# Strassen-type up projection: first two pairs of a layer summed and split on VectorE, early GpSimd sums, mean of squares read from PSUM

## The chip, the core and the metric

The kernel runs on one core of a Trainium2 chip. The metric is the device time of one execution in microseconds (us). Before the change three runs took 1553.64, 1553.91 and 1557.93 us, median 1553.91. The five engines named below are TensorE (PE in the rows; PEld is its weight load), VectorE (DVE), ScalarE (ACT), GpSimd (POOL) and SyncE (SP, which issues nearly all loads).

## What is computed

One step of a two-layer decoder trunk for 512 prompt tokens and 64 sample tokens (576 together), width 1024. Each layer has a mixing part and then an MLP of width 4096:

```python
for layer in range(DEPTH):
    h = rms_norm(x, g_mix[layer])
    mix, rows = ...                       # attention beside a gating or convolution branch
    x = x + mix
    h = rms_norm(x, g_mlp[layer])
    x = x + jnp.square(jax.nn.relu(h @ w_up[layer])) @ w_down[layer]
y = rms_norm(x, g_final)
```

All is in fp32, and the change concerns `h @ w_up` and the root mean square in front of it. A product of two fp32 matrices is made of three passes of a reduced type (`F32R`): each operand is split into a high part (a rounded copy) and a low part (value minus high part), and high by high, high by low and low by high are summed in PSUM.

## The kernel before

**Tiling of the MLP.** The 4096 columns of the up projection are worked in 16 pairs of 256 columns per layer; m numbers them through both layers (`NPR` is 16, so m % NPR is the place in the layer). Four pairs make a group (`PPG`); after each group the down projection adds the group's share to X in eight units of 128 columns. A pair is one 2 x 2 block product done with seven products in place of eight (`product`, j = 0 to 6, L2054), each 12 matmuls of 128 x 288. Products 1, 2, 4 and 6 use sums of the raw weight blocks a11, a12, a21, a22, which lie in `RAW`: SA = a21 + a22 (weights of product 1), SB = SA - a11 (product 2), a11 - a21 written over a21 (product 4), and a12 - SB (product 6), which before the change is written over SA.

**Who does what for a pair.** GpSimd (`make_sums`) makes the four sums and, in `first_low` and `second_low`, the low parts of products 0 and 3 (L649, L654). ScalarE makes the seven high parts (`half_high`, L833). VectorE makes the low parts of products 1, 2, 4, 5 and 6 (`half_low`, L1326), seven sums of products out of PSUM (`ff_sum`, L1336), the ReLU with the norm's scale (`ff_relu`, L1343) and the low parts of the result (`ff_low`, L1349). Each engine has its order written by hand; they meet only through semaphores. `up_pairs` on ScalarE and VectorE holds that order: in the body of pair p the engine finishes pair p - 1, prepares pair p + 1 and sums pair p.

**What gates what.** GpSimd starts the sums of pair m only when VectorE has made all five low parts of pair m - 1 (`pool.wait_ge(S["sw_low"], 5 * m)`), since SA is used by the last of them. PE starts product 2 of a pair only when the fifth `ff_sum` of the pair before is done (that frees its PSUM bank). `load_pair` on SyncE fills one of two RAW buffers; it waits for the low parts of products 3 and 5 of the pair two before, and for that pair's sums.

**Around it.** In the last eight units of the mixing part (`lift_parts`, `evac_parts`) X is finished, squared, and split for the seven products; pair 0 of the layer is prepared there. Then `rms` sums the squares into PSUM with TensorE, `mean` turns that into a mean on VectorE (L1408), and `root` takes logarithm and exponential on ScalarE (L888, L890). The split weights of a down unit are made by `next_high` on ScalarE (L751) and `next_low` on VectorE (L1218, called "the cut" below), one unit ahead of their use.

Of the kernel before, what the change touches and what calls it, by code (L numbers as in the profile page):

```python
# [19 lines left out]
def trunk(nc, x_prompt, x_sample, cache_fox_k, cache_fox_v, cache_fox_logf, cache_sb_k, cache_sb_v, state_conv,  # L20
# [8 lines left out]
    P = 128  # L29
# [5 lines left out]
    DM = x_prompt.shape[2]  # L35
# [27 lines left out]
    with ctx:  # L63
# [214 lines left out]
        def low_ready(m, j):  # L278

            return ("pool_low", 2 * m + POOL_LOW[j]) if j in POOL_LOW else ("sw_low", 5 * m + DVE_LOW[j])  # L280
# [6 lines left out]
        def half_weights(m, j):  # L287

            raw = RAW[m % 2]
            return (raw[:, 0:KH, 0:P], SA[:], SB[:], raw[:, KH:KT, 0:P], raw[:, 0:KH, P:2 * P], raw[:, KH:KT, P:2 * P], SA[:])[j]  # L290
# [153 lines left out]
        ST_PART, ST_NTOP, ST_DTOP, ST_DSUM, ST_NSUM, ST_DREC, ST_TOTAL = 12, 16, 20, 24, 28, 32, 36  # L444
# [10 lines left out]
        def _(sp):  # L455
# [33 lines left out]
            for L in range(2):  # L489
# [77 lines left out]
                def load_pair(p):  # L567
# [7 lines left out]
                    else:  # L575
                        sp.wait_ge(S["sw_low"], 5 * (m - 2) + DVE_LOW[5])
                        sp.wait_ge(S["pool_low"], 2 * (m - 1))
# [32 lines left out]
        def _(pool):  # L610
# [45 lines left out]
            def make_sums(L):  # L656

                for m in range(NPR * L, NPR * (L + 1)):
                    a11, a12 = half_weights(m, 0), half_weights(m, 3)
                    a21, a22 = half_weights(m, 4), half_weights(m, 5)  # L660
                    pool.wait_ge(S[f"s_in{m % 2}"], 16 * (m // 2 + 1))
                    if m > 0:
                        pool.wait_ge(S["sw_low"], 5 * m)
                    g.tensor_tensor(SA[:], a21, a22, ALU.add).then_inc(S["s_set"], 1)  # L664
                    if m % NPR:
                        first_low(m)
# [60 lines left out]
        def _(act):  # L727
# [48 lines left out]
            def lift_parts(z):  # L776

                def body(g, i, u, more):
# [11 lines left out]
                    A(G2[:, k, 0:2, :], x, ACT.Copy, scale=gain).then_inc(S["norm_high"], 1)  # L790
                    if i < KT - 1:
# [121 lines left out]
            for L in range(2):  # L913
# [261 lines left out]
                for i in range(KT):  # L1175
# [7 lines left out]
                    lift_parts(1 + 2 * L)(G_OUT[L] + i, i, i % 2, "next" if 2 < i < KT - 1 else None)  # L1183
# [1408 lines left out]
```

## Time and profile before

| | us |
|---|---|
| median of three runs | 1553.91 |
| the profiled execution | 1554.0 |
| its span | 1552.4 |
| PE busy | 1462.0 (94%) |
| DVE busy | 935.8 (60%) |
| ACT busy | 611.1 (39%) |
| POOL busy | 365.0 (24%) |

The profiled execution is an ordinary one: 0.1 us off the median. Its granted TensorE clock is 0.984 of full speed over the span, and full in the stretches that the change touches. The MLP of the first layer runs from about 388 to 798 us, that of the second from about 1139 to 1541 us. A row of a timeline gives start, duration, engine, line, operation, what it writes and reads, a count, and in brackets how long the engine had been idle before it and what ended that. The records of consecutive matmuls overlap, so the start of one to the start of the next is their pace.

### The profile page before, as it was taken

Reading aid. Unit: us, or ns where it says so; the run is one execution under the profiler, and the core shown is the slowest. Engines: PE = TensorE matmul, PEld = TensorE weight load, DVE = VectorE, ACT = ScalarE, POOL = GpSimd, SP = SyncE. Lnnn points to the kernel's source line nnn. Section 1 sums busy time; section 2 is a strip of 40 time slices with the busy share of each in tenths; the row PEclk is TensorE's granted clock in tenths of the full one; section 3 lists DMA queues with packets and bytes.
Section 4 is the critical chain, followed back from the end, with each engine's and each line's share of the span. In section 5 each row is a group of like instructions: output and inputs, shape, how many; then the busy total and the mean of one; then the engine's idle time right before and its main releaser. Section 6 shows DMA issues by size and latency. Waiting matters only on the chain.

```text
span 1552.4 us, 30361 instructions
## 1 busy us (share of the span) xinstructions
PE 1462.0 (94%) x11646; PEld 1356.1 (87%) x11646; DVE 935.8 (60%) x1492; ACT 611.1 (39%) x998; POOL 365.0 (24%) x315
## 2 busy tenths in 40 slices
PE   6999998889999999999999899998998999999996
PEld 6998865569889999999999877776998999999996
DVE  5553564538873846738543366676698477484764
ACT  3211243425542524425321265665465243342442
POOL 4400100001642525424000100110145162251600
PEclk9999999989999999999999899998999999999998
DMA  7322567753322322321252456675232313223112
GB/s 180 100 72 55 164 197 233 235 159 96 108 83 81 109 68 85 92 82 55 69 164 83 134 145 189 198 222 165 84 109 82 109 55 95 91 86 108 42 55 75
DMA packets 207895, 179.17 MB, mean 115 GB/s; under 512 B 9428, under 2 KB 171800, under 8 KB 207770
## 3 DMA queue, kind: packets, MB, share of 16 engines
q1 hardware_dynamic: 204234, 172.29, 37.5%
q0 software_dynamic: 3536, 5.20, 1.1%
q8 instruction: 80, 1.31, 0.4%
q14 instruction: 45, 0.37, 0.1%
HBM read 170.20 MB, written 7.26 MB: 114 GB/s over the span
## 4 chain that ended last, share of the span: by engine, by line
PE 61%; DVE 16%; issue 6%; POOL 6%; ACT 5%; SPq 4%; DMA 1%; DVEq 0%; ACTq 0%; POOLq 0%
PE BP L1997 33%; DVE WSL L1326 4%; PE BP L2054 3%; PE BU L2350 3%; PE BP L2060 2%; PE BD L2054 2%; DVE WL L1218 2%; POOL WSL L649 2%; POOL SB L668 2%; PE BK L2223 2%; PE BP L2008 2%; PE BD L2329 2%; POOL SA L664 1%; PE BD L2303 1%; ACT WSH L833 1%
## 5 line engine op out<-in xcount | busy, mean ns | idle before, releaser
L751 ACT ACTIVATE WH<-WR 128x1024 fp32r<-128x1024 f32 x101 | 106.5, 1054 | 300.9 <-PE BP L1997 295.0
L1245 DVE TENSOR_TENSOR X<-BP,X 128x288 f32<-128x288 f32 (+1 forms) x156 | 63.9, 451 | 194.6 <-PE BP L1997 175.5
L1218 DVE TENSOR_TENSOR WL<-WR,WH 128x1024 fp32r<-128x1024 f32 x124 | 161.1, 1300 | 32.0 <-ACT WH L741 17.2
L664 POOL TENSOR_TENSOR SA<-RAW 128x512 f32<-128x512 f32 x32 | 50.2, 1569 | 537.3 <-DVE WSL L1326 340.6
L1997 PE MATMUL BP<-ffH,WH 128*128 128x288 f32 x768 | 164.9, 295 | 6.9 <-DVE WL L1218 6.9
L1997 PE MATMUL BP<-ffH,WL 128*128 128x288 f32 x768 | 163.8, 294 | 0.0
L1997 PE MATMUL BP<-ffL,WH 128*128 128x288 f32 x768 | 163.2, 293 | 0.0
L1997 PE MATMUL BP<-HH,WH 128*128 128x288 f32 x608 | 131.4, 298 | 2.9 <-DVE WL L1218 2.9
L1997 PE MATMUL BP<-HH,WL 128*128 128x288 f32 x608 | 130.0, 295 | 0.0
L1997 PE MATMUL BP<-HL,WH 128*128 128x288 f32 x608 | 129.9, 295 | 0.0
L1997 PEld LDWEIGHTS BP<-ffH,WH 128*128 128x128 f32 x768 | 122.4, 188 | 8.4 <-issue 8.3
L1997 PEld LDWEIGHTS BP<-ffL,WH 128*128 128x128 f32 x768 | 122.7, 188 | 0.0
L1997 PEld LDWEIGHTS BP<-ffH,WL 128*128 128x128 f32 x768 | 122.4, 187 | 0.0
L1997 PEld LDWEIGHTS BP<-HH,WH 128*128 128x128 f32 x608 | 97.6, 189 | 4.1 <-DVE WL L1218 3.8
L1997 PEld LDWEIGHTS BP<-HH,WL 128*128 128x128 f32 x608 | 97.8, 188 | 0.0
L1997 PEld LDWEIGHTS BP<-HL,WH 128*128 128x128 f32 x608 | 97.8, 188 | 0.0
L961 ACT ACTIVATE KTB<-BK 128x512 f32<-128x512 f32 x80 | 47.8, 597 | 102.4 <-PE BK L2223 102.3
L833 ACT ACTIVATE WSH<-RAW 128x512 fp32r<-128x512 f32 x128 | 76.4, 621 | 12.4 <-PE BP L2054 10.8
L2223 PEld LDWEIGHTS BK<-ident,KR 128*128 128x128 f32 x384 | 43.0, 142 | 42.8 <-issue 35.9
L1326 DVE TENSOR_TENSOR WSL<-SA,WSH 128x512 fp32r<-128x512 f32 x64 | 65.3, 1020 | 16.5 <-ACT WSH L833 15.3
L2223 PE MATMUL BK<-ident,KR 128*128 128x128 f32 x384 | 61.2, 282 | 14.3 <-ACT KTB L961 8.2
L649 POOL TENSOR_TENSOR WSL<-RAW,WSH 128x512 fp32r<-128x512 f32 x32 | 50.6, 1582 | 91.7 <-ACT WSH L833 91.7
(437 smaller groups left out, 3903.6 us busy)
## 6 DMA issues: line engine op xcount, KB each, us to landing
RAW<-in_w_up_dram SPq DMA_DIRECT2D x32, 1024.0 KB, 5.4
WR<-in_w_down_dram SPq DMA_DIRECT2D x64, 512.0 KB, 3.9
KR<-in_cache_fox_k_dram SPq DMA_DIRECT2D x64, 256.0 KB, 3.0
KR<-in_cache_sb_k_dram SPq DMA_DIRECT2D x64, 256.0 KB, 2.9
VR<-in_cache_fox_v_dram SPq DMA_DIRECT2D x60, 256.0 KB, 3.1
VR<-in_cache_sb_v_dram SPq DMA_DIRECT2D x60, 256.0 KB, 3.2
WR<-in_w_in_odd_dram SPq DMA_DIRECT2D x24, 512.0 KB, 4.0
WR<-in_w_in_even_dram SPq DMA_DIRECT2D x20, 512.0 KB, 4.0
```

Source lines behind the costliest of these rows:

```text
L649: g.tensor_tensor(WSL[0][:], half_weights(m, 0), WSH[0][:].bitcast(F32), ALU.subtract).then_inc(S["pool_low"], 1)
L664: g.tensor_tensor(SA[:], a21, a22, ALU.add).then_inc(S["s_set"], 1)
L751: A(WH[1 - u][:], WR[1 - u][:], ACT.Copy).then_inc(S["w_high"], 1)
L833: A(WSH[j][:], half_weights(m, j), ACT.Copy).then_inc(S["sw_high"], 1)
L961: A(KTB[:, n // 4 % 2, :, n % 4 * P:(n % 4 + 1) * P], page_bank(L, n).rearrange("p (c k) -> p c k", c=CT), ACT.Copy).then_inc(S["kt_act"], 1)
L1218: V.tensor_tensor(WL[u][:], WR[u][:], WH[u][:].bitcast(F32), ALU.subtract).then_inc(S["w_low"], 1)
L1245: last = V.tensor_tensor(x, B[(2 * u if bank is None else bank) + h][:, 0:TH], x, ALU.add)
L1326: V.tensor_tensor(WSL[j][:], half_weights(m, j), WSH[j][:].bitcast(F32), ALU.subtract).then_inc(S["sw_low"], 1)
L1997: last = M(B[b + h][:, 0:TH], w[w0][:, k, :], x[:, k, h * TH:(h + 1) * TH], start=(k == 0 and n == 0), stop=(k == KT - 1 and n == 2))
L2054: last = M(bank[:, 0:TH], w[j][:, k, :], x[:, kk, e, :], start=(k == 0 and n == 0), stop=(k == KH - 1 and n == 2))
L2223: last = TR(page_bank(L, n)[:, c * P:(c + 1) * P], KR[:, n % 4, c * P:(c + 1) * P], ident[:])
L2350: last = M(BU[:, 0:TH], w[u][:, k, :], x[:, k, h * TH:(h + 1) * TH], start=(k == 0 and n == 0), stop=(k == KT - 1 and n == 2))
```

## The change

It has five parts.

1. In pairs 0 and 1 of each layer, VectorE makes the low parts of products 0 and 3 too. In pair 0 GpSimd keeps three sums and VectorE makes the fourth; in pair 1 VectorE makes all four (`make_sum`).
2. The fourth sum is written over a12 in RAW and no more over SA, in every pair. So GpSimd may start the sums of pair m when VectorE has made the low part of product 2 of pair m - 1, and `load_pair` has to wait for the low part of product 6. GpSimd's order in a pair becomes three sums, low part 0, low part 3, fourth sum.
3. ScalarE reads the sum of squares from PSUM (logarithm with scale 1/1024 and the epsilon as bias) in place of VectorE's `mean`.
4. In the last units of the output projection the cuts of units 6 and 7 are made in the middle of the body before, no more at the head of their own.
5. At the start of the down projection of groups 0 to 2, the weights of the third unit are cut ahead of the high and low parts of the next pair, where they stood between them.

```diff
         def low_ready(m, j):
-            return ("pool_low", 2 * m + POOL_LOW[j]) if j in POOL_LOW else ("sw_low", 5 * m + DVE_LOW[j])
+            lead = 2 * (m // NPR) + min(m % NPR, 2)
+            if m % NPR < 2:
+                return "sw_low", 5 * m + 2 * lead + j + 1
+            return ("pool_low", 2 * (m - lead) + POOL_LOW[j]) if j in POOL_LOW else ("sw_low", 5 * m + 2 * lead + DVE_LOW[j])
...
-            return (raw[:, 0:KH, 0:P], SA[:], SB[:], raw[:, KH:KT, 0:P], raw[:, 0:KH, P:2 * P], raw[:, KH:KT, P:2 * P], SA[:])[j]
+            return (raw[:, 0:KH, 0:P], SA[:], SB[:], raw[:, KH:KT, 0:P], raw[:, 0:KH, P:2 * P], raw[:, KH:KT, P:2 * P], raw[:, KH:KT, 0:P])[j]
...
                     else:
-                        sp.wait_ge(S["sw_low"], 5 * (m - 2) + DVE_LOW[5])
-                        sp.wait_ge(S["pool_low"], 2 * (m - 1))
+                        for j in (3, 6):
+                            sp.wait_ge(S[low_ready(m - 2, j)[0]], low_ready(m - 2, j)[1])
                         sp.wait_ge(S["s_set"], 4 * (m - 1))
...
                 for m in range(NPR * L, NPR * (L + 1)):
+                    if m % NPR == 1:
+                        continue
...
-                    if m > 0:
-                        pool.wait_ge(S["sw_low"], 5 * m)
+                    if m % NPR:
+                        pool.wait_ge(S["s_set"], 4 * m)
+                        pool.wait_ge(S["sw_low"], low_ready(m - 1, 2)[1])
                     g.tensor_tensor(SA[:], a21, a22, ALU.add).then_inc(S["s_set"], 1)
-                    if m % NPR:
-                        first_low(m)
                     pool.wait_ge(S["s_set"], 4 * m + 1)
                     g.tensor_tensor(SB[:], SA[:], a11, ALU.subtract).then_inc(S["s_set"], 1)
                     g.tensor_tensor(a21, a11, a21, ALU.subtract).then_inc(S["s_set"], 1)
                     if m % NPR == 0:
-                        first_low(m)
-                        second_low(m)
+                        continue
+                    first_low(m)
+                    second_low(m)
                     pool.wait_ge(S["s_set"], 4 * m + 2)
-                    pool.wait_ge(S["sw_low"], 5 * m + DVE_LOW[1])
-                    g.tensor_tensor(SA[:], a12, SB[:], ALU.subtract).then_inc(S["s_set"], 1)
-                    if m % NPR:
-                        second_low(m)
+                    pool.wait_ge(S["pool_low"], low_ready(m, 3)[1])
+                    g.tensor_tensor(a12, a12, SB[:], ALU.subtract).then_inc(S["s_set"], 1)
...
                 r = R1 if z == 2 else R
-                act.wait_ge(S["rms_mean"], z + 1)
-                A(r[:], r[:], ACT.Ln).then_inc(S["rms_ln"], 1)
-                act.wait_ge(S["rms_ln"], z + 1)
+                if z % 2:
+                    act.wait_ge(S["rms_sum"], z + 1)
+                    for bank, b0, t0, n in rms_parts(z):
+                        last = A(r[:, t0:t0 + n], B[bank][:, b0:b0 + n], ACT.Ln, scale=1.0 / DM, bias=stat(ST_EPS))
+                    last.then_inc(S["rms_ln"], 1)
+                    act.wait_ge(S["rms_ln"], z + 1)
+                    act.sem_inc(S["rms_mean"], 1)
...
                     if grp < FG - 1:
                         m = NPR * L + PPG * (grp + 1)
-                        for j in range(3):
-                            half_high(m, j)
                         only_high(g + 1, 1, 1, "next")
-                        for j in range(3, 6):
+                        for j in range(6):
                             half_high(m, j)
...
                     low(0)
                     low(1)
+                    half_low(m, 3)
                     low(2)
+                    make_sum(m, 3)
                     add_square(z, i)
...
                     if p == 0:
                         half_low(m, 6)
-                        mean(1 + 2 * L)
                         ff_sum(m, 0)
+                        make_sum(m + 1, 0)
                         ff_sum(m, 1)
+                        half_low(m + 1, 0)
+                        make_sum(m + 1, 1)
                         ff_sum(m, 2)
                         ff_sum(m, 3)
                         half_low(m + 1, 1)
                         ff_sum(m, 4)
                         ff_sum(m, 5)
                         half_low(m + 1, 2)
+                        make_sum(m + 1, 2)
+                        half_low(m + 1, 3)
                         dve.wait_ge(S["rms_scale"], 2 + 2 * L)
                         ff_relu(m, 1)
                         half_low(m + 1, 4)
+                        make_sum(m + 1, 3)
                         half_low(m + 1, 5)
...
                     if i == KT - 1:
-                        half_low(NPR * L, 1)
+                        for j in range(2):
+                            half_low(NPR * L, j)
...
                         evac_add(g, 0, 0, None)
+                        next_low(g + 1, 1, "next")
                         half_low(m, 1)
                         half_low(m, 2)
-                        evac_add(g + 1, 1, 1, "next")
+                        evac_add(g + 1, 1, 1, None)
                         half_low(m, 4)
                         half_low(m, 5)
```

## Rows read from the trace of the kernel before

**Rows 1.** The page: span, and busy time of each engine.

```profile
span 1552.4 us, 30361 instructions
...
PE 1462.0 (94%) x11646; PEld 1356.1 (87%) x11646; DVE 935.8 (60%) x1492; ACT 611.1 (39%) x998; POOL 365.0 (24%) x315
```

**Rows 2.** Stretches: first group, then second group (us, PE, PEld, DVE, ACT, POOL, clock).

```profile
376.00:456.00 80.00, 72.96 (x529) 70.43 (x528) 69.58 (x99) 46.05 (x76) 41.77 (x27) 1.00 0.31 93
456.00:553.00 97.00, 95.67 (x720) 95.20 (x721) 60.92 (x89) 36.36 (x56) 37.07 (x25) 1.00 0.29 87
```

**Rows 3.** Timeline of PE in the first layer's MLP: matmuls behind an idle stretch.

```profile
407.62 0.37 PE L2054 MATMUL BK<-K2H,WSH 128*128 128x288 f32 x1 [1.08 <-POOL WSL L654]
419.19 0.40 PE L2054 MATMUL BD<-K2H,WSH 128*128 128x288 f32 x1 [1.67 <-DVE SQS L1336]
432.76 0.40 PE L2054 MATMUL BP<-K2H,WSH 128*128 128x288 f32 x1 [1.66 <-DVE TMP L1336]
448.95 0.54 PE L2008 MATMUL BP<-ffH,WH 128*128 128x288 f32 x2 [0.23 <-DVE ffL L1349]
454.36 0.43 PE L2008 MATMUL BP<-ffH,WL 128*128 128x288 f32 x2
455.91 0.52 PE L1997 MATMUL BP<-ffH,WH 128*128 128x288 f32 x2 [1.12 <-DVE WL L1218]
530.96 0.40 PE L2054 MATMUL BP<-K2H,WSH 128*128 128x288 f32 x1 [0.21 <-DVE TMP L1336]
```

**Rows 4.** Timeline of POOL: one whole pair, and the next one's first sum.

```profile
410.52 1.68 POOL L664 TENSOR_TENSOR SA<-RAW 128x512 f32<-128x512 f32 x1 [3.05 <-DVE WSL L1326]
412.16 1.81 POOL L649 TENSOR_TENSOR WSL<-RAW,WSH 128x512 fp32r<-128x512 f32 x1
413.93 1.75 POOL L668 TENSOR_TENSOR SB<-SA,RAW 128x512 f32<-128x512 f32 x1
...
418.57 1.28 POOL L654 TENSOR_TENSOR WSL<-RAW,WSH 128x512 fp32r<-128x512 f32 x1
424.06 1.71 POOL L664 TENSOR_TENSOR SA<-RAW 128x512 f32<-128x512 f32 x1 [4.21 <-DVE WSL L1326]
```

**Rows 5.** Timeline of DVE: the same operations beside GpSimd and alone.

```profile
409.69 0.68 DVE L1326 TENSOR_TENSOR WSL<-SA,WSH 128x512 fp32r<-128x512 f32 x1
...
412.90 1.62 DVE L1326 TENSOR_TENSOR WSL<-SA,WSH 128x512 fp32r<-128x512 f32 x1
414.44 0.44 DVE L1336 TENSOR_TENSOR SQS<-SQS,BD 128x288 f32<-128x288 f32 x1
416.38 1.11 DVE L1326 TENSOR_TENSOR WSL<-SB,WSH 128x512 fp32r<-128x512 f32 x1 [1.50 <-ACT WSH L833]
...
418.69 0.45 DVE L1336 TENSOR_TENSOR SQS<-SQS,BD 128x288 f32<-128x288 f32 x1
...
423.23 0.68 DVE L1326 TENSOR_TENSOR WSL<-SA,WSH 128x512 fp32r<-128x512 f32 x1
```

**Rows 6.** Timeline of DVE at the start of the first down projection.

```profile
450.06 0.82 DVE L1245 TENSOR_TENSOR X<-BP,X 128x288 f32<-128x288 f32 x2 [1.16 <-PE BP L2008]
...
453.46 2.31 DVE L1218 TENSOR_TENSOR WL<-WR,WH 128x1024 fp32r<-128x1024 f32 x1
...
457.99 1.22 DVE L1218 TENSOR_TENSOR WL<-WR,WH 128x1024 fp32r<-128x1024 f32 x1
```

**Rows 7.** Timeline of ACT: PSUM read, the logarithm, high parts.

```profile
393.08 0.39 ACT L840 ACTIVATE TMP<-BD 128x288 f32<-128x288 f32 x1
...
398.81 0.69 ACT L888 ACTIVATE R<-R 128x576 f32<-128x576 f32 x1 [1.35 <-DVE R L1408]
```

**Rows 8.** Timeline of the SP queue: loads of pairs 4 and 5.

```profile
422.19 0.37 SPq L579 DMA_DIRECT2D RAW<-in_w_up_dram  x1
436.90 0.37 SPq L579 DMA_DIRECT2D RAW<-in_w_up_dram  x1
```

**Rows 9.** The page, DMA issues: KB of one and us to landing.

```profile
RAW<-in_w_up_dram SPq DMA_DIRECT2D x32, 1024.0 KB, 5.4
```

More of the change, by code:

```diff
@@ L443, in trunk @@
         ST_TOP, ST_SUM, ST_REC = 0, 4, 8
-        ST_PART, ST_NTOP, ST_DTOP, ST_DSUM, ST_NSUM, ST_DREC, ST_TOTAL = 12, 16, 20, 24, 28, 32, 36
+        ST_PART, ST_NTOP, ST_DTOP, ST_DSUM, ST_NSUM, ST_DREC, ST_TOTAL, ST_EPS = 12, 16, 20, 24, 28, 32, 36, 93
         def stat(col, n=1):
@@ L790, in body @@
                     A(G2[:, k, 0:2, :], x, ACT.Copy, scale=gain).then_inc(S["norm_high"], 1)
+                    if i < KT - 2:
+                        next_high(g + 1, 1 - u, "next")
                     if i < KT - 1:
@@ L886, in root @@
                 r = R1 if z == 2 else R
-                act.wait_ge(S["rms_mean"], z + 1)
-                A(r[:], r[:], ACT.Ln).then_inc(S["rms_ln"], 1)
-                act.wait_ge(S["rms_ln"], z + 1)
+                if z % 2:
[5 more added lines that the diff above has]
+                    act.sem_inc(S["rms_mean"], 1)
+                else:
+                    act.wait_ge(S["rms_mean"], z + 1)
+                    A(r[:], r[:], ACT.Ln).then_inc(S["rms_ln"], 1)
+                    act.wait_ge(S["rms_ln"], z + 1)
                 A(r[:], r[:], ACT.Exp, scale=-0.5).then_inc(S["rms_scale"], 1)
@@ L1182, in _ @@
                             half_high(NPR * L, j)
-                    lift_parts(1 + 2 * L)(G_OUT[L] + i, i, i % 2, "next" if 2 < i < KT - 1 else None)
+                    lift_parts(1 + 2 * L)(G_OUT[L] + i, i, i % 2, "next" if 2 < i < KH + 1 else None)
                 g = G_MLP[L]
@@ L1299, in body @@
                     V.tensor_tensor(G2[:, k, 4, :], G2[:, k, 2, :], G2[:, k, 0, :], ALU.subtract).then_inc(S["t_set"], 1)
+                    if i < KT - 2:
+                        next_low(g + 1, 1 - u, "next")
                     if i < KT - 1:
@@ L1321, in evac_parts, with make_sum @@
                 return body
+            def make_sum(m, i):
+                a11, a12 = half_weights(m, 0), half_weights(m, 3)
+                a21, a22 = half_weights(m, 4), half_weights(m, 5)
+                if i == 0:
+                    dve.wait_ge(S[f"s_in{m % 2}"], 16 * (m // 2 + 1))
+                elif i == 1:
+                    dve.wait_ge(S["s_set"], 4 * m + 1)
+                elif i == 3:
+                    dve.wait_ge(S["s_set"], 4 * m + 3)
+                    dve.wait_ge(S["sw_low"], low_ready(m, 3)[1])
+                out, x, y, op = [(SA[:], a21, a22, ALU.add), (SB[:], SA[:], a11, ALU.subtract),
+                                 (a21, a11, a21, ALU.subtract), (a12, a12, SB[:], ALU.subtract)][i]
+                V.tensor_tensor(out, x, y, op).then_inc(S["s_set"], 1)
             def half_low(m, j):
@@ L1935, in _ @@
                     dve.sem_inc(S["evac_dve"], n_side[1])
+                V.memset(stat(ST_EPS), EPS)
                 V.memset(SQS[:], 0.0).then_inc(S["sqs_zeroed"], 1)
@@ L1944, in _ @@
                     if i == KT - 1:
-                        half_low(NPR * L, 1)
-                    evac_parts(1 + 2 * L)(G_OUT[L] + i, i, i % 2, "next" if 2 < i < KT - 1 else None, bank=4 if i == 2 else None)
+                        for j in range(2):
+                            half_low(NPR * L, j)
+                    evac_parts(1 + 2 * L)(G_OUT[L] + i, i, i % 2, "next" if 2 < i < KH + 1 else None, bank=4 if i == 2 else None)
                 g = G_MLP[L]
```

## The prediction

> **What bounds the kernel now.** I read the busy times first: PE is busy 1462.0 of 1552.4 us [rows 1], so the change can win only PE's idle time in the MLPs. The windows place it. The first group of a layer, with its lead-in, leaves PE 80.00 - 72.96 = 7.0 us idle; a later group only 97.00 - 95.67 = 1.3 us [rows 2]. Then I went to PE's timeline and asked what ended each wait [rows 3]. The pace is one matmul per 0.132 us (the two matmuls at 454.36 give the next at 454.62), so a product takes 1.587 us and a pair 11.1 us; a gap costs the idle time in the row plus some 0.15 us. In the first group PE waits for GpSimd's low part at 407.62, for VectorE's sums at 419.19 and 432.76, and for the low part of the MLP's values at 448.95. In each later group two waits are left: about 0.36 us at product 2 of its last pair (530.96), and 1.29 us for the cut of the third down unit (455.91). The second is found before groups 1 to 3 of both layers, six times.
>
> What makes VectorE late is an idle wait inside a loop of two engines: VectorE stands 1.50 us at 416.38 [rows 5], because SB is finished by GpSimd only at 413.93 + 1.75 = 415.68 [rows 4], because GpSimd began this pair at 410.52, when VectorE had made its last low part (409.69 + 0.68). GpSimd itself waited 3.05 and 4.21 us. The loop turns once per 424.06 - 410.52 = 13.5 us, more than PE's 11.1.
>
> **How the two engines share.** A VectorE operation on two SBUF tiles of 512 columns takes 0.68 us alone and 1.62 beside GpSimd; a GpSimd operation takes 1.28 alone and 1.75 to 1.81 beside VectorE; a VectorE sum out of PSUM takes 0.44 in either case [rows 4, 5]. The starts and ends fit a turn-taking: the operation that comes second waits for the first to end, then the other goes. 412.90 + 1.62 = 414.52 is 0.59 after GpSimd's operation of 412.16 ended at 413.97. So while both have work, each turn is one operation of each and takes 413.93 - 412.16 = 1.77 us, and every GpSimd operation that meets a VectorE one costs VectorE up to 1.2 us. All steps below are worked with this: 1.22 us for GpSimd's hold, 0.55 to 0.6 for VectorE's, 0.37 for a PSUM sum behind another, 1.72 from the end of low part 2 to the end of the fifth sum (416.38 + 1.11 = 417.49 to 418.69 + 0.45 = 419.14).
>
> The Trainium skill ("SBUF — State Buffer", section "SBUF: two separate sides") states that VectorE with two SBUF inputs and GpSimd share a port pair as an exclusive lock for a whole instruction. By that rule taken strictly a turn would be 1.28 + 0.68 = 1.96 us; the row says 1.77, and the row is used. With 1.96 and some 28 turns more on VectorE's path than before, the sum below would be 5 us higher.
>
> **Part 1, head of the layer.** Removed: two GpSimd low parts and one sum of pair 0, two low parts and four sums of pair 1, and VectorE's mean (two PSUM operations, 2 x 0.37). Added on VectorE: four low parts and five sums, 9 x 0.61 = 5.5 us. That looks like a loss on a full engine, but GpSimd is then silent there. Walking the order through, pair 0 is prepared 0.5 us sooner, PE waits about 0.5 us once at product 3 in place of twice at product 2, and pair 1 starts 0.8 us earlier than before. Its wait at 407.62 goes, and it ends near 411.9 in place of 414.0.
>
> **Part 1 and 2, pair 2.** Here the win is lost again. GpSimd may not start pair 2 before VectorE's fourth sum of pair 1, about 406.1, and now makes three sums ahead of low part 0. Four operations at 1.77 us from there (the first waits 0.5 us for VectorE) end at 413.3, so PE starts pair 2 0.6 us earlier than before and not 2. All six GpSimd operations run without a pause until 417 and interleave with six of VectorE's; low part 2 is done at 417.5 and the fifth sum at 419.15. Before it was 419.14 [rows 5]. The idle 1.50 us is gone, and the turns took its place.
>
> **Pair 3 and the first down units.** Product 2 starts at 430.9, 1.9 us earlier than 432.76. But by then GpSimd has the gate and the weights for pair 4 (the load waits for low part 6, one to two us later than part 5 [rows 8], and lands 5.4 us on [rows 9], near 430.3) and makes its three early sums between 432 and 438, exactly while VectorE does the cut, low part 4, ReLU and low part 5 of pair 3. Three turns cost 3 us: product 5 waits till 438.3, where it ran at 437.5 before. The MLP values come later by as much, and the first down unit ends 0.7 us later than before (450.55 for 449.85). So the first group costs +0.7 per layer.
>
> **Part 5, start of the down projection.** The cut goes ahead: ScalarE's high part is made 0.2 us after the unit ends, the cut is done 2.4 us after it, and PE needs it after 4.76 us. The wait of 1.29 us goes. What is late next is the cut of the fourth unit. Between them VectorE has low parts 1, 2, 4, 5 and GpSimd low parts 0 and 3, the fourth sum, and now two early sums of the following pair: five turns of 1.77 us from 2.45 us on, then the cut itself, 1.1. That ends 11.9 us after the unit's end, and PE is there at 4.76 + 6.35 = 11.1. New wait 0.87 us, net -0.42, three times per layer. Its bounds: 0 (the cut gets its turn before GpSimd's second sum; alone it takes 1.22 [rows 6]) and 1.9 (one more turn).
>
> **Groups 1 to 3.** GpSimd enters with three sums done, so the first pairs run freely. From 9.6 us after the group's start its operations run back to back again. At two points GpSimd's low part 3 and VectorE's low part 1 come within 0.05 us of each other, and each decides 1.2 us. Walked through, product 2 of the last pair waits 1.25, 0.45 or 0 us (0.36 before), and the three early sums of the next group then delay the ReLU. The first down unit ends 1.7, 1.0, 0.9 or 0.25 us later than before over the four outcomes; I take 0.9 (one tie each way) for groups 1 and 2. In group 3 no early sums follow, and the same outcome wins the 0.36: -0.35.
>
> **Part 3 and 4.** ScalarE reads two PSUM banks, 2 x 0.39, where one logarithm took 0.69 after VectorE's 0.81 [rows 7]. The scale comes 2.5 us earlier, and nobody waits for it: the ReLU sits behind other work, and PE's product 6, which waits for the bank, comes 2 us after it. Without that cover it is worth at most the 1.35 us that ScalarE idled, per layer. The earlier cuts of units 6 and 7 lie in bodies whose end waits for PE; 0 either way, at worst one cut, 1.2 us. Setting the epsilon is one small operation in VectorE's idle time. These are at nothing.
>
> **Sum.** Per layer: +0.7 - 3 x 0.42 + 2 x 0.9 - 0.35 = +0.9. Two layers: +1.8 us on the profiled execution's 1554.0 us, 1555.8. That execution is 0.1 us above the median of 1553.9, so I predict 1556.
>
> **Rivals.**
> - Faster: the early sums don't hurt. If the turns fall so that VectorE wins the ties and the fourth unit's cut isn't late, the layer has +0.7 - 3 x 1.29 + 2 x 0.25 - 0.35 = -3.0, both -6: 1548. If in addition the waits in the first group go (407.62, 419.19, 432.76: some 4.5 us per layer), 1539. For: VectorE's idle 1.50 and GpSimd's 4.21 us are really removed. Against: the loop already holds 6 x 1.28 + 9 x 0.65 us of shared-tile work in 13.5 us.
> - Slower: GpSimd's early sums take VectorE's turns. If GpSimd wins each tie, the layer has +0.7 - 1.26 + 2 x 1.7 + 0.9 = +3.7: 1561.5. It decides at the last pair of a group, at products 2 to 5, as soon as three early sums meet low parts 4 and 5. For: 1.62 in place of 0.68 in the rows. Against: PE had almost 2 us of cover at product 5 in later groups.
> - The change doesn't take effect in later groups: the load of the next pair, which now waits for low part 6, lands too late for early sums. Then groups 1 to 3 keep their 0.36 and lose 1.29 three times per layer, with no new wait: 1554 + 1.4 - 7.7 = 1547.5. Against: two buffers, and 5.4 us to land against 10 or more of slack, except pair 6.
>
> **How the numbers follow.** Forecast (within 1551 to 1559) 0.5; slower rival 0.25; the two faster ones 0.25. The range has 1548 below and 1562 above. About 0.3%, 4.7 us, is what a measurement of this kernel can tell from no change: faster than 1549.2 0.25, slower than 1558.6 0.25, between 0.5.
>
> **What would show it.** Right: VectorE's wait for SB at L1326 gone; GpSimd's sums of pair 5 during the down units; PE's wait for the cut at the third down unit gone and one near 0.9 us at the fourth; PE still waiting 2 to 3 us at product 2 of pair 2; low parts 4 and 5 of the last pairs at 1.6 us. Wrong: no wait at the fourth unit, or VectorE's L1326 operations mostly at 0.7 us.

## The result, and the profile after

The changed kernel took 1550.85 us, the median of 20 runs (1547.88 to 1555.15); the kernel before, run beside it, took 1555.64 us (20 runs, 1552.23 to 1560.47). The ratio is 0.997, 95% interval 0.9961 to 0.9979: 4.7 us faster (3.3 to 6.1). I had forecast a loss of 2 us, so the sign was wrong. The predicted time, 1556.0, was 5.1 us too high. The measured one lies inside the whole range of 1548 to 1562, on the side of the faster rival, and 0.15 us below the 1551 to 1559 that I gave the forecast itself. The profiled execution took 1551.75 us. Its page:

```profile
span 1550.1 us, 30360 instructions
PE 1459.6 (94%) x11646; PEld 1354.6 (87%) x11646; DVE 978.9 (63%) x1508; ACT 610.3 (39%) x1000; POOL 352.4 (23%) x297
```

VectorE is busy 43 us more than in [rows 1]. Nearly all of it comes with the early sums (the three sums that GpSimd now makes for a pair while VectorE is still busy with the pair before): a run below takes only these back and has VectorE busy for 937.2 us, 1.4 more than before. The time is spent in operations that take longer beside GpSimd. The stretches of rows 2 again, and then the whole MLP of each layer, from the first product to the last down unit:

```profile
376.00:456.00 80.00, 73.90 (x537) 71.41 (x535) 73.12 (x106) 44.55 (x76) 27.38 (x17) 1.00 0.31 94
456.00:553.00 97.00, 96.32 (x727) 95.85 (x726) 67.58 (x89) 36.55 (x57) 39.96 (x25) 1.00 0.30 89
...
389.19:783.72 394.53, 385.77 (x2881) 381.55 (x2880) 283.94 (x384) 156.80 (x245) 138.11 (x84) 1.00 0.29 86
...
1137.80:1534.42 396.62, 388.58 (x2911) 384.82 (x2909) 279.72 (x386) 155.76 (x244) 137.54 (x84) 1.00 0.27 80
```

The same two MLPs, and the stretch between them, in the kernel before:

```profile
388.12:783.31 395.19, 385.32 (x2880) 381.59 (x2879) 260.82 (x379) 157.01 (x244) 142.50 (x92) 1.00 0.29 86
783.31:1138.92 355.61, 333.20 (x2876) 290.37 (x2875) 203.03 (x312) 169.57 (x269) 31.37 (x25) 0.97 0.50 150
1138.92:1536.87 397.95, 388.35 (x2908) 384.79 (x2909) 259.25 (x381) 156.16 (x243) 142.43 (x92) 1.00 0.27 80
```

These two lengths, 395.19 + 397.95 = 793.14 us before and 394.53 + 396.62 = 791.15 after, are the best ruler of this case. TensorE's clock is full in them, and a copy of a kernel repeats their sum to 1.3 us or better, while whole executions of one kernel differ by 7 to 8 us. (TensorE ends the first MLP of the kernel before at 784 us; the 798 given ahead of the prediction is too late.)

TensorE's waits in the first layer of the kernel after:

```profile
414.40 0.37 PE L2092 MATMUL BP<-K1H,WSH 128*128 128x288 f32 x1 [1.07 <-POOL WSL L652]
416.71 0.38 PE L2092 MATMUL BP<-K1H,WSH 128*128 128x288 f32 x1 [0.48 <-DVE WSL L1356]
419.97 0.40 PE L2092 MATMUL BD<-K2H,WSH 128*128 128x288 f32 x1 [1.42 <-DVE SQS L1366]
431.83 0.40 PE L2092 MATMUL BP<-K2H,WSH 128*128 128x288 f32 x1 [0.48 <-DVE TMP L1366]
439.06 0.37 PE L2092 MATMUL BK<-K2H,WSH 128*128 128x288 f32 x1 [1.62 <-DVE WSL L1356]
...
463.13 0.53 PE L2035 MATMUL BP<-ffH,WH 128*128 128x288 f32 x2 [0.49 <-DVE WL L1229]
...
725.55 0.40 PE L2092 MATMUL BP<-K2H,WSH 128*128 128x288 f32 x1 [0.71 <-DVE TMP L1366]
```

Against [rows 3]: the wait of 1.08 at 407.62 is gone, that of 1.67 at 419.19 became 0.48 and 1.42 in pair 2, with 1.07 ahead of them at the pair's first product, and 1.66 at 432.76 became 0.48 at product 2 and 1.62 at product 5. The cut of the third down unit is no longer waited for (1.12 at 455.91 before). The cut of the fourth is, 0.49 us at 463.13. The grouped waits of TensorE say it for all six group changes. Before (waited for: us in total, times, longest):

```profile
PE BP L1997 <- DVE WL L1218: 9.7, 9, 1.2
```

and after:

```profile
PE BP L2035 <- DVE WL L1229: 5.7, 9, 1.2
```

Three of the nine waits in either line lie outside the MLPs and stay; the other six are those at the third unit before and at the fourth after.

The cause in the first group is in GpSimd's timeline. It makes the three sums of pair 2, both low parts and the fourth sum without a pause, at 1.7 us each:

```profile
407.40 1.63 POOL L670 TENSOR_TENSOR SA<-RAW 128x512 f32<-128x512 f32 x1 [41.06 <-DVE RAW L1351]
409.12 1.69 POOL L672 TENSOR_TENSOR SB<-SA,RAW 128x512 f32<-128x512 f32 x1
...
412.47 1.79 POOL L652 TENSOR_TENSOR WSL<-RAW,WSH 128x512 fp32r<-128x512 f32 x1
414.21 1.81 POOL L657 TENSOR_TENSOR WSL<-RAW,WSH 128x512 fp32r<-128x512 f32 x1
416.16 1.55 POOL L680 TENSOR_TENSOR RAW<-RAW,SB 128x512 f32<-128x512 f32 x1
```

VectorE beside it takes 1.78 and 1.41 us for low parts that take 0.68 alone. In pair 3 it meets the early sums of pair 4 and takes as long for low part 4 (433.70) and low part 5 (437.16), and 1.37 us for the ReLU (435.87), which takes 0.76 where GpSimd is silent:

```profile
414.79 1.78 DVE L1356 TENSOR_TENSOR WSL<-SA,WSH 128x512 fp32r<-128x512 f32 x1
...
416.85 1.41 DVE L1356 TENSOR_TENSOR WSL<-SB,WSH 128x512 fp32r<-128x512 f32 x1
...
433.70 1.77 DVE L1356 TENSOR_TENSOR WSL<-RAW,WSH 128x512 fp32r<-128x512 f32 x1
...
435.87 1.37 DVE L1373 SCALAR_TENSOR_TENSOR TMP<-TMP,R 128x576 f32<-128x576 f32 x1
437.16 1.75 DVE L1356 TENSOR_TENSOR WSL<-RAW,WSH 128x512 fp32r<-128x512 f32 x1
```

So VectorE's idle 1.50 us for SB [rows 5] is gone and the turns stand in its place, as forecast.

### The profile page after: what moved, and what is told of

Read it like the earlier page. It is cut to its first block, busy times and chain, and to the rows that moved or that the text cites. A ratio compares the mean times of both kernels' runs of the same rounds, so it can differ in the third digit from the quotient of the medians.

```text
span 1550.1 us, 30360 instructions
## 1 busy us (share of the span) xinstructions
PE 1459.6 (94%) x11646; PEld 1354.6 (87%) x11646; DVE 978.9 (63%) x1508; ACT 610.3 (39%) x1000; POOL 352.4 (23%) x297
## 4 chain that ended last, share of the span: by engine, by line
PE 65%; DVE 18%; issue 6%; ACT 5%; SPq 4%; DMA 1%; DVEq 0%; POOL 0%; ACTq 0%
PE BP L2035 32%; DVE WSL L1356 5%; PE BP L2092 5%; PE BD L2092 4%; PE BU L2388 3%; PE BP L2098 2%; DVE WL L1229 2%; PE BK L2261 2%; PE BP L2046 2%; PE BU L2092 2%; PE BK L2092 2%; PE BD L2367 2%; PE BD L2341 1%; DVE PP L1691 1%; ACT WH L754 1%
## 5 line engine op out<-in xcount | busy, mean ns | idle before, releaser
L838 ACT ACTIVATE WSH<-RAW 128x512 fp32r<-128x512 f32 x160 | 96.3, 624 | 67.4 <-PE BP L2092 28.6
L1356 DVE TENSOR_TENSOR WSL<-RAW,WSH 128x512 fp32r<-128x512 f32 x104 | 121.8, 1176 | 0.4 <-ACT WSH L838 0.4
```

The source lines that it names most:

```text
L838: A(WSH[j][:], half_weights(m, j), ACT.Copy).then_inc(S["sw_high"], 1)
L1356: V.tensor_tensor(WSL[j][:], half_weights(m, j), WSH[j][:].bitcast(F32), ALU.subtract).then_inc(S["sw_low"], 1)
```

## The experiments

**The theory (T):** the time follows from the turns of GpSimd and VectorE (where both have operations on SBUF tiles ready, one of each goes at a time). The early sums win nothing by themselves, they cost turns at the end of each group and at the fourth down unit, and part 5 wins the gain by the third unit's wait. **A first rival:** the early sums bring the gain, because GpSimd no longer makes VectorE wait. **A second:** the gain is in parts 3 and 4 (the mean, the cuts of the mixing part) or in code that the change didn't touch. All MLP times below are sums over both layers, in us, from the same kind of row as above.

**The two kernels once more.** Unchanged copies, to see how far one trace can be trusted.

> The changed kernel once more, for a second trace and an own ratio. Theory T: where two engines' operations meet they take turns, and the outcome is fixed except for near ties; so the MLP stretches last 394.5 and 396.6 us again, each within 1.2 us (one tie), which is 2.0 us less in sum than before, and the fourth down unit waits 0.66 us. Then the ratio is 0.9987 and the 4.8 us between the medians of 20 runs must be partly outside the MLPs. Rival R: the whole 4.8 us is in the MLPs and the one trace was an unlucky one; then these stretches are some 3 us shorter in sum here.

> The kernel before, a second trace. T: its MLP stretches are 395.2 and 398.0 us again within 0.3 us, since nothing in them is a near tie, while the stretch between the MLPs (355.6 us in the first trace, 349.7 to 355.9 in the others) differs by some us with the landing times of the cache pages. Rival: the MLP stretches themselves differ by 2 us or more from one execution to the next.

The copy of the kernel after took 1550.48 us (12 runs), ratio 0.998 (0.9968 to 0.9992), with MLPs of 393.20 + 396.68 = 789.88. The copy of the kernel before took 1557.78 us in its single run, with MLPs of 395.31 + 397.99 = 793.30. So before is 793.2, and after 790 to 791. What moves the kernel after is the last group of layer 0. In the first trace of it the weights land later: GpSimd's first sum of the last pair starts at 711.85 behind a DMA, and TensorE then waits 0.71 us at 725.55. First trace, GpSimd and then VectorE:

```profile
711.85 1.76 POOL L670 TENSOR_TENSOR SA<-RAW 128x512 f32<-128x512 f32 x1 [1.68 <-DMA RAW<-in_w_up_dram]
...
721.10 1.77 DVE L1356 TENSOR_TENSOR WSL<-SA,WSH 128x512 fp32r<-128x512 f32 x1
```

The copy:

```profile
710.92 1.50 POOL L670 TENSOR_TENSOR SA<-RAW 128x512 f32<-128x512 f32 x1 [0.77 <-DMA RAW<-in_w_up_dram]
...
719.49 0.68 DVE L1356 TENSOR_TENSOR WSL<-SA,WSH 128x512 fp32r<-128x512 f32 x1
```

A load 0.9 us later turned a low part of 0.68 us into one of 1.77. From the third down unit to the next down projection this group took 84.58 us in the one trace and 83.29 in the other; before it took 83.07.

**Part 5 alone**, on the kernel before:

```diff
-                        for j in range(3):
-                            half_high(m, j)
                         only_high(g + 1, 1, 1, "next")
-                        for j in range(3, 6):
+                        for j in range(6):
                             half_high(m, j)
...
                         evac_add(g, 0, 0, None)
+                        next_low(g + 1, 1, "next")
                         half_low(m, 1)
                         half_low(m, 2)
-                        evac_add(g + 1, 1, 1, "next")
+                        evac_add(g + 1, 1, 1, None)
```

> The kernel before with part 5 alone (the third down unit's cut ahead of the next pair's parts). T: the wait of 1.29 us at the third unit goes, and one of 0.7 to 0.9 us comes at the fourth, since GpSimd still has five operations there that take turns with VectorE; net -0.4 to -0.6 six times, 2.5 to 3.8 us faster than before, all waits of the up pairs as before. Rival A: the wait at the fourth unit comes only from the early sums of the changed kernel; then it is absent here and this kernel is 7.7 us faster than before.

It took 1550.42 us (12 runs), ratio 0.9979 (0.9967 to 0.9992), with MLPs of 790.04: as much as the whole change wins. The third unit's wait is gone, and TensorE waits at the fourth instead:

```profile
465.84 0.53 PE L1996 MATMUL BP<-ffH,WH 128*128 128x288 f32 x2 [0.64 <-DVE WL L1216]
```

Six times 1.29 less 0.80 (the idle 0.64 and the lead to the next matmul) makes 2.9 us; the stretches say 3.2. So part 5 alone is enough for a gain of this size. Is it also needed?

**The change without part 5**, the same lines the other way round on the kernel after:

> The changed kernel without part 5: at the start of a down projection the old order (high and low parts 1 and 2 of the next pair ahead of the cut). T (turns): with the early sums made, ScalarE no longer waits for SB there and GpSimd is free when VectorE makes low parts 1 and 2, so the cut is done before the third unit needs it even in the old order, and with fewer operations left to take turns the fourth unit's wait goes as well: the two MLP stretches together are 4 us shorter than the changed kernel's (785.9 for 789.9), 7 us shorter than before. Rival B: part 5 carries the whole gain and parts 1 to 4 nothing; then the 1.29 us wait is back six times and the stretches are as before, 793 us.

1546.93 us (6 runs), ratio 0.9946 (0.9928 to 0.9964), with MLPs of 785.43. The expectation, which walked this order through, had 785.9; the prediction had not walked it. With the early sums in place, part 5 costs 4.5 to 5.7 us, though by itself it wins 3. The answer stands in the first microseconds of the down projection. With part 5, ScalarE makes the unit's high part (1.06 us) ahead of the pair's, so GpSimd gets its first high part late and starts together with VectorE. From there each turn is contended. VectorE of the kernel after:

```profile
453.87 1.79 DVE L1356 TENSOR_TENSOR WSL<-SA,WSH 128x512 fp32r<-128x512 f32 x1
455.58 1.78 DVE L1356 TENSOR_TENSOR WSL<-SB,WSH 128x512 fp32r<-128x512 f32 x1
...
460.70 2.31 DVE L1229 TENSOR_TENSOR WL<-WR,WH 128x1024 fp32r<-128x1024 f32 x1
```

Without part 5 (here everything lies 2.4 us later in the span) GpSimd makes low part 0 before VectorE comes, and then waits 1.71 us for the high part of product 3. GpSimd:

```profile
452.61 1.34 POOL L652 TENSOR_TENSOR WSL<-RAW,WSH 128x512 fp32r<-128x512 f32 x1 [11.86 <-ACT WSH L838]
455.67 1.46 POOL L657 TENSOR_TENSOR WSL<-RAW,WSH 128x512 fp32r<-128x512 f32 x1 [1.71 <-ACT WSH L838]
```

and in that pause VectorE makes low parts 1 and 2 at 0.68 us each:

```profile
454.69 0.68 DVE L1358 TENSOR_TENSOR WSL<-SA,WSH 128x512 fp32r<-128x512 f32 x1
455.29 0.68 DVE L1358 TENSOR_TENSOR WSL<-SB,WSH 128x512 fp32r<-128x512 f32 x1
455.89 2.32 DVE L1231 TENSOR_TENSOR WL<-WR,WH 128x1024 fp32r<-128x1024 f32 x1
```

The cut ends at 458.2 and the third unit starts at 458.52, with no idle time before it; nor does the fourth unit wait. In the kernel before, the same two low parts took 1.04 and 1.55 us, because GpSimd was making sums of this pair just then:

```profile
450.80 1.04 DVE L1326 TENSOR_TENSOR WSL<-SA,WSH 128x512 fp32r<-128x512 f32 x1
...
451.99 1.55 DVE L1326 TENSOR_TENSOR WSL<-SB,WSH 128x512 fp32r<-128x512 f32 x1 [0.15 <-ACT WSH L833]
```

The early sums take GpSimd out of VectorE's way here by themselves, and with it the third unit's wait goes. Here the first rival is right, and the theory's "win nothing by themselves" is wrong: the turns are as it says, but it priced part 5 as if SB were still late.

**The early sums taken back**, parts 1, 3, 4 and 5 kept, and of part 2 the place and order of the fourth sum (over a12, behind low part 3) and the later load:

```diff
-                        pool.wait_ge(S["sw_low"], low_ready(m - 1, 2)[1])
+                        pool.wait_ge(S["sw_low"], low_ready(m - 1, 6)[1])
                     g.tensor_tensor(SA[:], a21, a22, ALU.add).then_inc(S["s_set"], 1)
+                    if m % NPR:
+                        first_low(m)
...
-                    first_low(m)
                     second_low(m)
```

> The changed kernel with GpSimd's old gate and order (sums of a pair only after VectorE's low part 6 of the pair before, low part 0 behind the first sum), so parts 1, 3, 4 and 5 without the early sums. T: part 1 wins nothing by itself, since GpSimd starts pair 2 at the same time as before; PE's waits of 1.66 us at product 2 of pairs 2 and 3 of the first group are back, and the sum of the MLP stretches is that of part 5 alone, 790 us. Rival: the sums on VectorE in pairs 0 and 1 win time by themselves, 1 to 2 us per layer: 787 us.

1551.53 us (10 runs), ratio 0.9983 (0.9966 to 1.0), with MLPs of 790.36, the same as part 5 alone within 0.3 us. Product 2 of pairs 2 and 3 waits 1.65 us each, as before, and the fourth unit 0.63 us, as with part 5 alone:

```profile
417.83 0.40 PE L2093 MATMUL BD<-K2H,WSH 128*128 128x288 f32 x1 [1.65 <-DVE SQS L1367]
...
431.57 0.40 PE L2093 MATMUL BP<-K2H,WSH 128*128 128x288 f32 x1 [1.65 <-DVE TMP L1367]
...
460.75 0.53 PE L2036 MATMUL BP<-ffH,WH 128*128 128x288 f32 x2 [0.63 <-DVE WL L1230]
...
529.82 0.40 PE L2093 MATMUL BP<-K2H,WSH 128*128 128x288 f32 x1 [0.56 <-DVE TMP L1367]
```

The equal sum hides two effects that cancel. From the first product to the third down unit this kernel takes 65.0 us in each layer, where part 5 alone takes 66.50 and 66.07: parts 1, 3 and 4 together win 1.1 to 1.5 us per layer there, and TensorE's wait of 1.08 us in pair 1 is gone. From third unit to third unit it takes 97.13 where part 5 alone takes 96.59, and from there to the last down projection of a layer 84.22 for 83.85. Parts 1, 3 and 4 change nothing in those groups, so what is left of part 2 costs 1.45 us per layer; the row at 529.82 shows where, 0.56 us in place of 0.21 [rows 3]. With the early sums back, in the kernel after, the later groups are shorter (96.44 for 97.13) and the first is longer (66.93 for 65.0).

**Parts 3 and 4 taken back.** `mean`, `root` and the places of the cuts of units 6 and 7 as in the kernel before, the rest as changed:

```diff
-                    if i < KT - 2:
-                        next_high(g + 1, 1 - u, "next")
...
-                    lift_parts(1 + 2 * L)(G_OUT[L] + i, i, i % 2, "next" if 2 < i < KH + 1 else None)
+                    lift_parts(1 + 2 * L)(G_OUT[L] + i, i, i % 2, "next" if 2 < i < KT - 1 else None)
...
                         half_low(m, 6)
+                        mean(1 + 2 * L)
                         ff_sum(m, 0)
```

> The changed kernel without parts 3 and 4: the mean on VectorE again, and the cuts of units 6 and 7 of the output projection at the head of their own bodies. T: both lay beside other work; part 3 returns two PSUM operations, 0.73 us, to VectorE in a stretch where it runs without a pause, so pair 1 comes up to 0.7 us later, and GpSimd's gate for pair 2 with it: 789.9 to 791.3 us for the two MLP stretches. Rival: the scale that comes 2.5 us earlier shortens more than that, and the sum is 793 or more.

1550.45 us (10 runs), ratio 0.9977 (0.9963 to 0.9992), with MLPs of 791.42. That is 0.3 us above the one trace of the kernel after and 1.5 above the other. By the times it can't be told from nothing, but the first group tells it: from the first product to the third down unit it takes 67.36 and 67.35 us, against 66.93 or 66.94 in all four layers traced of the kernel after. Parts 3 and 4 win 0.42 us per layer. Without them TensorE waits in pair 1, and the kernel after has no such wait:

```profile
411.99 0.37 PE L2080 MATMUL BP<-K2H,WSH 128*128 128x288 f32 x1 [0.31 <-DVE WSL L1344]
```

Which of the two parts wins it was not tested. The last group of layer 0 took the slower way here too (84.22 us, as the first trace's 84.58 above). Ahead of the first product, where part 4 and some of part 1 lie, there is nothing of the kind: from TensorE's last wait there to the first product it is 25.62 and 25.91 us before, 25.70 and 25.69 in the first trace of after, and 25.74 twice here. So the second rival has 0.8 us of the gain and not the rest; and the untouched code is ruled out by the MLP stretches, which hold 2.0 and 3.3 us in two traces.

**Where the early sums cost.** First, the sums of a new group's first pair left out (the only kernel here that doesn't compute everything: these three sums are missing from the result):

```diff
+                    if m % NPR and m % PPG == 0:
+                        pool.sem_inc(S["s_set"], 3)
+                    else:
                         g.tensor_tensor(SA[:], a21, a22, ALU.add).then_inc(S["s_set"], 1)
                         pool.wait_ge(S["s_set"], 4 * m + 1)
                         g.tensor_tensor(SB[:], SA[:], a11, ALU.subtract).then_inc(S["s_set"], 1)
                         g.tensor_tensor(a21, a11, a21, ALU.subtract).then_inc(S["s_set"], 1)
```

> The changed kernel with the three early sums of each group's first pair (except the layer's first) left out, only their semaphore counted: that part of the result is not computed. T: with no GpSimd operation beside the cut, low parts 4 and 5 and the ReLU of the last pair, the waits of 0.35 and 1.62 us there vanish and the first group's down projection starts 2 us earlier per layer; its low parts 4 and 5 take 0.68 us and not 1.77. Rival: the last pair is late for its own chain; then the waits stay at 1.0 us or more.

1543.1 us in a single run, with MLPs of 782.22: 8.9 and 7.7 us below the two traces of the kernel after. The three sums cost that much where they lie, though GpSimd is busy only 23% of the time. VectorE's low parts at the end of pair 3 are back at their own length:

```profile
433.27 0.68 DVE L1359 TENSOR_TENSOR WSL<-RAW,WSH 128x512 fp32r<-128x512 f32 x1
...
436.78 0.68 DVE L1359 TENSOR_TENSOR WSL<-RAW,WSH 128x512 fp32r<-128x512 f32 x1
```

The wait of 1.62 us at product 5 of pair 3 is gone, and the first down projection starts 50.66 us after the first product, against 53.29 in the kernel after: 2.6 us in the first group.

**Then the early sums held.** One wait more on GpSimd keeps the sums of a group's second pair until the cut of the fourth down unit is done:

```diff
                         pool.wait_ge(S["sw_low"], low_ready(m - 1, 2)[1])
+                        if m % PPG == 1:
+                            pool.wait_ge(S["w_low"], G_MLP[L] + KT * (m % NPR // PPG - 1) + 6)
```

> The changed kernel, but GpSimd holds the early sums of each group's second pair until the fourth down unit's cut is made. T: only three of its operations are left beside VectorE's there, so the wait of 0.66 us at the fourth unit goes, six times: 4.0 us faster than the changed kernel (0.9945 of before in ratio), nothing else changed. Rival: the wait is ScalarE's or PE's and stays; then no difference.

1542.80 us (6 runs), ratio 0.9936 (0.9917 to 0.9956), with MLPs of 785.18. The wait at the fourth unit is gone, and the MLPs are 4.7 us shorter than the copy's 789.88; six times the 0.66 that this wait cost is 4.0. The medians are 7.7 us apart. The other 3 us are in no MLP. The stretch between the MLPs was short in this trace, 349.67 us against 355.61 in the kernel before, but the copy's was 350.72, so it accounts for 1 us of the 3; the rest stays open:

```profile
781.11:1130.78 349.67, 328.51 (x2877) 286.24 (x2875) 202.07 (x314) 169.20 (x269) 29.41 (x23) 0.98 0.51 152
```

**Both held**: in addition the sums of a group's first pair wait for low part 5 of the pair before.

```diff
+                        elif m % PPG == 0:
+                            pool.wait_ge(S["sw_low"], low_ready(m - 1, 5)[1])
```

> As the one before, and GpSimd also holds the sums for the first pair of the next group until VectorE has made low part 5 of the last pair of this one. T: in the last pair of the first group the waits of 0.35 and 1.62 us at products 3 and 5 go, about 2 us per layer, and the first down units of groups 1 and 2 lose their 0.24 us waits; another 4 to 5 us faster. Rival: the last pair is late for its own work, not for GpSimd's early sums; then the waits stay and this equals the run before.

A miss: 1546.12 us (6 runs), ratio 0.9946 (0.9929 to 0.9964), with MLPs of 785.60, no better than one hold. Low part 5 is free, and the next two operations pay instead:

```profile
434.88 0.69 DVE L1360 TENSOR_TENSOR WSL<-RAW,WSH 128x512 fp32r<-128x512 f32 x1
...
435.96 1.68 DVE L1377 SCALAR_TENSOR_TENSOR TMP<-TMP,R 128x576 f32<-128x576 f32 x1
437.57 1.75 DVE L1360 TENSOR_TENSOR WSL<-RAW,WSH 128x512 fp32r<-128x512 f32 x1
```

TensorE waits 1.60 us at product 6 in place of 1.62 at product 5. The sums must leave the whole tail of the pair alone, not one operation of it.

**Held until the cuts**: the first pair's sums wait for the cut of the second down unit.

```diff
+                        elif m % PPG == 0:
+                            pool.wait_ge(S["w_low"], G_MLP[L] + KT * (m % NPR // PPG - 1) + 4)
```

> As hold_start, and the three sums for the next group's first pair are held until VectorE has made the cut of the second down unit, where its own work is mostly PSUM sums. Holding them only to low part 5 moved the collision from low part 5 to low part 6 and won nothing. T: the waits of 0.35 and 1.62 us in the last pair of the first group go, one collision with the ReLU behind costs up to 1.2 us: 1 to 4 us less than hold_start in the sum of the stretches (781 to 784 for 785.2). Rival: the ReLU's delay costs as much as was won: 785.

1540.85 us (5 runs), ratio 0.9911 (0.9891 to 0.993), 13.8 us faster than the kernel before and the best of all. Its MLPs:

```profile
393.28:781.32 388.04, 383.27 (x2881) 381.21 (x2879) 272.73 (x384) 156.78 (x245) 130.70 (x84) 1.00 0.30 87
...
1136.68:1527.84 391.16, 386.40 (x2910) 384.46 (x2909) 270.58 (x386) 155.78 (x244) 130.29 (x84) 1.00 0.28 81
```

Their sum, 779.20, is 14.0 us below before, so the whole gain is in the MLPs. It is even 3 us below the kernel without the sums, which keeps the collision at the fourth unit. GpSimd now makes the second pair's sums while VectorE is idle, at 1.3 us each, the first of them:

```profile
463.01 1.30 POOL L674 TENSOR_TENSOR SA<-RAW 128x512 f32<-128x512 f32 x1 [2.46 <-DVE WL L1233]
```

What is left of waits in a layer is that of pair 2 (1.08, 0.48 and 1.42 us), 0.47 at product 2 of pair 3, and about half a microsecond twice at the low part of the values. The hold on the first pair's sums was not run alone, nor either hold without part 5.

All kernels in one table (us; the MLPs from one trace each, the median with its own comparison):

| kernel | MLPs | median | ratio to before |
|---|---|---|---|
| before | 793.1, copy 793.3 | 1555.64 | 1 |
| after | 791.2, copy 789.9 | 1550.85 | 0.997 |
| part 5 alone | 790.0 | 1550.42 | 0.9979 |
| after, early sums taken back | 790.4 | 1551.53 | 0.9983 |
| after, parts 3 and 4 taken back | 791.4 | 1550.45 | 0.9977 |
| after, part 5 taken back | 785.4 | 1546.93 | 0.9946 |
| after, a group's first three sums left out | 782.2 | 1543.1 (one run) | |
| one hold | 785.2 | 1542.80 | 0.9936 |
| both held | 785.6 | 1546.12 | 0.9946 |
| held until the cuts | 779.2 | 1540.85 | 0.9911 |

## Why the prediction was right or wrong

**The turns: right.** No wait for SB is left for VectorE, GpSimd runs back to back at 1.55 to 1.82 us, and low parts 4 and 5 of the last pair take 1.75 to 1.77. The Trainium skill ("SBUF — State Buffer", section "SBUF: two separate sides") states that of a GpSimd operation that reads SBUF and a VectorE operation with two SBUF inputs, the one that starts first has the shared port pair for its whole instruction. The trace agrees in kind: the operations alternate, and each waits for the other. Taken strictly it doesn't come out: kept apart the two take 1.30 and 0.68 us, 1.98 together, and a turn is 1.7 to 1.8 us here. The 5 us of loss by the strict rule did not come.

**First group, +0.7 per layer: right.** From the first product to the third down unit it took 67.79 us before and 66.94 after in layer 0 (67.36 and 66.93 in layer 1). With the third unit's 1.29 (1.34) taken out of before that is +0.44 and +0.91. The parts were near too. Pair 2's first product waits 1.07 us (the walk had pair 1's end at 411.9 and low part 0 at 413.3), its next two 0.48 and 1.42, together just short of the 2 to 3 forecast. From product 2 to product 5 of pair 3 it is 439.06 - 431.83 = 7.2 us, in the forecast 438.3 - 430.9 = 7.4.

**Start of the down projection, -0.42 each: right in kind, 0.2 us off in size.** The third unit's wait went and the fourth unit's came. It cost 0.66 us (0.49 idle) where I had 0.87, so the net is -0.63, six times: 1.3 us in all.

**Groups 1 and 2, +0.9 each: the step that failed.** I walked two near ties through and took one win each way. From third unit to third unit the groups of layer 0 took 97.09 and 97.11 us before, 96.44 and 96.43 after (96.46 and 96.66 in layer 1). The -0.65 is the exchange of the two unit waits (-1.29 + 0.66), so up to the end of its first down units a group lost 0.0 where I had +0.9. The up projection itself is 0.45 us shorter (44.46 for 44.9; the wait at product 2 of the last pair is gone), and the down projection gives this back, since TensorE waits 0.19 us for the late MLP values there (some 0.4 with the lead to the next matmul). It is nearest to the outcome of 0.25, in which VectorE wins both ties, and the rows of the kernel after show it winning them. In the last pair of group 1, VectorE's low part 1 starts 0.12 us ahead of GpSimd's low part 3 and takes its 0.68:

```profile
526.63 0.68 DVE L1356 TENSOR_TENSOR WSL<-SA,WSH 128x512 fp32r<-128x512 f32 x1
...
526.75 1.72 POOL L657 TENSOR_TENSOR WSL<-RAW,WSH 128x512 fp32r<-128x512 f32 x1 [1.93 <-ACT WSH L838]
```

The same lead stands at both ties of all four groups in the two layers (513.76 and 513.88 in the pair before). Four such groups are 3.6 us of the miss of the sum, and with them at 0.0 the forecast would have been a gain. Ties of 0.05 us couldn't be called from the trace of before: the working had slips as large as that (414.52 is 0.55 after 413.97 and not 0.59; from 417.49 to 419.14 it is 1.65 and not 1.72). And an average of four outcomes stood in the sum where one of them held in all four of these groups, which measure within 0.25 us of each other.

**Group 3, -0.35: right in three of the four groups traced.** From the third down unit to the next down projection it took 83.07 and 83.11 us before. In both layers of the copy and in layer 1 of the first trace it took 83.29; with the fourth unit's 0.66 taken out that is -0.44 to -0.48. In layer 0 of the first trace it took 84.58, so +0.85, by the late load shown above.

**Parts 3 and 4 at nothing: a small miss.** Together they win 0.42 us per layer in the first group. I had said that nobody waits for them; without them TensorE waits 0.31 us in pair 1.

**The sum.** With the measured terms a layer is near +0.7 - 3 x 0.63 + 0 - 0.4 = -1.6, both -3.2; forecast was +1.8. The two traces say -2.0 and -3.3. The medians say -4.7 (3.3 to 6.1) and, for the copy, -3.1 (1.2 to 5.0). The last 1.4 us between stretches and medians stay open; the stretch between the MLPs alone moves by more from run to run.

**The rivals.** The faster one (VectorE wins the ties) is what happened, in half: it also had the fourth unit's cut on time, and that was late. One hold on GpSimd makes it so and gives 1542.80. The slower one (GpSimd wins the ties) showed in the last group of layer 0 of two traces, that of the kernel after and that without parts 3 and 4. The load didn't come too late for the early sums, but its "10 or more of slack" wasn't there: in the later groups it is mostly the load that lets GpSimd start the sums of a group's last pair and of the next group's first (idle until then for 0.56 to 1.68 us in the first trace), so its time of landing can move the ties. That rival's sum gives 1547.7 and not 1547.5.

**What no step had.** I priced part 5 against the kernel before, where its 1.29 us is real. Beside part 2 it is not: the early sums let VectorE pass the low parts at 0.68 us, and part 5's order makes GpSimd start late and collide. The parts of this change don't add up: -3.2 for part 5, -7.8 for the rest, and -2.0 to -3.3 for both together. The -7.8 is the third unit's wait, six times (6 x 1.29 = 7.7), with nothing new at the fourth; the rest cancels (the six later up projections are 0.45 us shorter each, the first group and the starts of the down projections longer by as much in all). That the early sums take it away beside the old order of the down projection stood in none of my cases.

## What to carry to other kernels

When GpSimd and VectorE both work on fp32 tiles in SBUF, as here, work moved to idle GpSimd isn't free: ask of each moved operation which VectorE operations it will meet and whether TensorE waits for those. Two waits that hold GpSimd until VectorE's urgent operations are done brought the kernel from 4.7 to 13.8 us below the one before. Price the parts of a change against each other, not each against the kernel before: a step that removes a wait is worth nothing, or less, once another step has removed it too. Compare a run with the kernel before group by group and not by its sum alone: two sums were equal here while 1.5 us was won in one group and lost in three others. Where two engines meet within about 0.1 us, take one outcome for all repetitions, and keep the other as a case of its own.

## What was unexpected of the hardware

A start that shifts by less than a microsecond decides 1.1 us: with GpSimd's first sum at 711.85 for 710.92, a later low part of VectorE took 1.77 in place of 0.68 us, and the group 1.3 us longer.

A longer VectorE operation loses no more than a short one: the cut of 1024 columns takes 1.21 to 1.23 us alone and 2.31 to 2.32 beside GpSimd, 1.1 more, the same as 1.77 for 0.68.

The stretch between the MLPs, which the kernels here change only in its last 26 us and in how it is entered, took 355.61 us in the kernel before, 355.91 with both held and 349.67 with one hold, at a granted clock of 0.97, 0.97 and 0.98 of the full 2.4 GHz and with TensorE busy for 333.20, 332.54 and 328.51 us. The same kernel shows it as well: 354.08 us in the first trace of the kernel after, 350.72 in its copy. A single span can therefore hide or fake the whole effect of this change; the stretches at full clock can't.
